# Router logits from rows not yet normalized, with seven unused products ahead of the first transposes

## The edit

The transposes read X1 in place of XH, so that the logits are sums over rows that are not normalized. VectorE puts the normalization in afterwards: logits times the row's root, plus minus mean times root times `w_sum`, plus `lgb`. `w_sum` is the column sum of `wr`, made by sixteen more products with a matrix of ones. Behind these stand seven products of ones with 512 columns of `wr` whose result nothing reads. ScalarE writes XH of a tile after that tile's copies. X1 is no longer scaled by ALPHA; at the end it is multiplied by ALPHA times the identity where the identity stood.

```diff
-                sp.wait_ge(x1_scaled, t + 1)
+                sp.wait_ge(x1_ready, t + 1)
                 sp.dma_start(x1_dram[t * P:(t + 1) * P, :], X1[:, t, :]).then_inc(x1_out, 16)
...
+            def keep_busy(count, width):
+
+                for _ in range(count):
+                    nc.tensor.matmul(bank[5][:, 0:width], ones, wr.rearrange("p k n -> p (k n)")[:, 0:width], start=True, stop=True)
+
...
             pe.wait_ge(wr_scaled, 1)
+            pe.wait_ge(shift_copied, 1)
+            for k in range(KD):
+                mm = nc.tensor.matmul(bank[3][:, 64:64 + NG + NE], ones, wr[:, k, :], start=(k == 0), stop=(k == KD - 1))
+            mm.then_inc(shift_out, 1)
+            keep_busy(7, S)
             for n in range(4 * TS):
                 t, q = divmod(n, 4)
                 if n >= 4:
                     pe.wait_ge(h_evac, n - 3)
                 if q == 0:
-                    pe.wait_ge(xh_ready, t + 1)
+                    pe.wait_ge(x1_ready, t + 1)
                 for i in range(4):
-                    mm = nc.tensor.transpose(bank[(0, 1, 6, 7)[n % 4]][:, i * P:(i + 1) * P], XH[:, t, (4 * q + i) * P:(4 * q + i + 1) * P], ident)
+                    mm = nc.tensor.transpose(bank[(0, 1, 6, 7)[n % 4]][:, i * P:(i + 1) * P], X1[:, t, (4 * q + i) * P:(4 * q + i + 1) * P], ident)
                 mm.then_inc(h_out, 1)
...
-            weighed(0, ident, X1b[:, 0, :], True)
-            weighed(1, ident, X1b[:, 1, :], True)
+            weighed(0, alpha_ident, X1b[:, 0, :], True)
+            weighed(1, alpha_ident, X1b[:, 1, :], True)
...
-            for t in range(TS):
-                act.wait_ge(x_rstd_ready, t + 1)
-                nc.scalar.activation(XH[:, t, :], X1[:, t, :], ACT.Identity, bias=nmean[:, t, :], scale=rstd2[:, t, :]).then_inc(xh_ready, 1)
-                act.wait_ge(xh_ready, t + 1)
-                nc.scalar.activation(X1[:, t, :], X1[:, t, :], ACT.Copy, scale=ALPHA).then_inc(x1_scaled, 1)
+            act.wait_ge(shift_out, 2)
+            nc.scalar.copy(w_sum, bank[3][:, 64:64 + NG + NE]).then_inc(shift_copied, 1)
+            for t in range(TS):
                 for q in range(4):
                     n = 4 * t + q
                     act.wait_ge(h_out, n + 1)
                     nc.scalar.copy(h2[:, n % 4, :], bank[(0, 1, 6, 7)[n % 4]][:, :]).then_inc(h_evac, 1)
+                act.wait_ge(x_rstd_ready, t + 1)
+                nc.scalar.activation(XH[:, t, :], X1[:, t, :], ACT.Identity, bias=nmean[:, t, :], scale=rstd2[:, t, :]).then_inc(xh_ready, 1)
...
-                after(v.scalar_tensor_tensor(X1[:, t, :], Z[:, t, :], rstd[:, t, :], lna_b[:, 1, :], ALU.mult, ALU.add))
+                v.scalar_tensor_tensor(X1[:, t, :], Z[:, t, :], rstd[:, t, :], lna_b[:, 1, :], ALU.mult, ALU.add).then_inc(x1_ready, 1)
+                dve.wait_ge(x1_ready, t + 1)
...
+            dve.wait_ge(lgb_ready, 1)
+            dve.wait_ge(shift_copied, 2)
+            dve.wait_ge(x_rstd_ready, TS)
+            row = lambda ap: ap.rearrange("p (o n) -> p o n", o=1)
+            after(v.tensor_tensor(lg_add, bc(nmean, P, TS, NG + NE), bc(row(w_sum), P, TS, NG + NE), ALU.mult))
+            after(v.tensor_tensor(lg_add, lg_add, bc(row(lgb), P, TS, NG + NE), ALU.add))
             dve.wait_ge(logits_out, 1)
-            dve.wait_ge(lgb_ready, 1)
-            br = lgb.rearrange("p (o n) -> p o n", o=1)
-            after(v.tensor_tensor(lg, bank[2][:, 0:TS * (NG + NE)].rearrange("p (t n) -> p t n", t=TS), bc(br, P, TS, NG + NE), ALU.add))
+            after(v.tensor_tensor(lg, bank[2][:, 0:TS * (NG + NE)].rearrange("p (t n) -> p t n", t=TS), bc(rstd2, P, TS, NG + NE), ALU.mult))
+            after(v.tensor_tensor(lg, lg, lg_add, ALU.add))
...
             for t in range(TS):
-                o = v.tensor_scalar_mul(diag0[:, t, :], ident, wtok[:, t, 0:1])
-            o.then_inc(diag_ready, 1)
+                v.tensor_scalar_mul(diag0[:, t, :], ident, wtok[:, t, 0:1])
+            v.tensor_scalar_mul(alpha_ident, ident, ALPHA).then_inc(diag_ready, 1)
```

More of the change, by code:

```diff
@@ L188, in build @@
         lgb = at(rt + 0.625, NG + NE)
+        w_sum = at(rt + 0.8, NG + NE)
+        lg_add = at(rt + 12.625, TS, NG + NE)
         gl = at(rt + 1, TS, NG)
@@ L263, in build @@
         sq = at(148, D)
+        alpha_ident = at(146.5, P)
         zsum_f, zneg, zvar, zroot = (at(146 + i / 16, TS, 1) for i in range(4))
@@ L385, in build @@
         diag_ready = sem("diag_ready")
-        x1_scaled = sem("x1_scaled")
+        x1_ready = sem("x1_ready")
         z_begun = sem("z_begun")
@@ L847, in _ @@
             mm.then_inc(counts_out, 1)
-            pe.wait_ge(shift_copied, 1)
+            pe.wait_ge(shift_copied, 2)
             for t in range(TS):
@@ L943, in _ @@
                     pe.wait_ge(z_summed, t - 1)
-                    weighed(t, ident, X1b[:, t, :], True)
+                    weighed(t, alpha_ident, X1b[:, t, :], True)
                 pe.wait_ge(token_rows_in[t], 16 + 64)
```

## What the kernel has to compute

```python
xl = _ln_affine(ALPHA * xl + mod_l[2][:, None, :] * mix_l, ln_a_g[i], ln_a_b[i])   # X1 of the kernel
hl = _modulate(_layernorm(xl), mod_l[3], mod_l[4])                                 # h * (1 + scale) + shift
...
p_g = jax.nn.softmax((h @ w_rg).astype(jnp.float32) + b_rg, axis=-1)               # 4 groups
wg, gidx = lax.top_k(p_g, 1)
logit_e = ((h @ w_re).astype(jnp.float32) + b_re).reshape(N, N_GROUPS, EXPERTS_PER_GROUP)
logit_in = logit_e[jnp.arange(N), gidx[:, 0]]                                      # 8 experts of the group
we, eidx = lax.top_k(jax.nn.softmax(logit_in, axis=-1), TOP_K)                     # 2 of them
...
(jax.nn.silu(xblk @ w_gate[e]) * (xblk @ w_up[e])) @ w_down[e]                     # per block of rows of one expert
...
xl = _ln_affine(ALPHA * xl + mod_l[5][:, None, :] * y_l, ln_f_g[i], ln_f_b[i])
```

## Baseline

| what | value |
| --- | --- |
| median of three runs | 1985.81 us (1985.76 to 1987.86) |
| the profiled execution: its time, its span | 1990.45 us, 1988.6 us |
| busy share of the span: PE, DVE, ACT, POOL | 85%, 41%, 21%, 14% |
| bytes moved | 508.50 MB, mean 256 GB/s |
| transposes and logits of the router (lines 837, 825), PE busy | 17.0 us and 28.1 us, between 1078 and 1123 us |
| last piece of the chain of waits | starts at 1979.57 us, 2.35 us long, VectorE |

### Profiler output for the unedited kernel

One profiled execution on the slowest core, in us unless ns is written; L12 is line 12 of the kernel. 1 busy time (PEld: TensorE's weight loads), 2 busy tenths in 40 slices (PEclk: granted clock), 3 DMA queues, 4 the chain that ended last, 5 costly groups with the idle time before them and its releaser, 6 DMA issues. The chain is left out here.

```text
span 1988.6 us, 26303 instructions
## 1 busy us (share of the span) xinstructions
PE 1692.6 (85%) x10002; PEld 989.7 (50%) x10003; DVE 815.4 (41%) x1050; ACT 410.5 (21%) x628; POOL 274.9 (14%) x320
## 2 busy tenths in 40 slices
PE   3779999999999989989996648759877939998894
PEld 0258888878877445568885612213222303332332
DVE  5067667632997058853327312102111202221225
ACT  0261123322244246642212200000000000000001
POOL 0000013310054000000003021102111202221110
PEclk9989999999999899999997579969887969999997
DMA  9957788832223330023204659989999999999946
GB/s 403 421 209 310 304 320 342 321 139 93 98 85 114 140 127 1 1 117 119 103 1 169 254 209 399 396 316 398 400 396 400 392 344 373 395 387 396 400 183 253
DMA packets 149131, 508.50 MB, mean 256 GB/s; under 512 B 11920, under 2 KB 11936, under 8 KB 114896
## 3 DMA queue, kind: packets, MB, share of 16 engines
q1 hardware_dynamic: 134096, 448.34, 58.3%
q10 hardware_dynamic: 5088, 35.71, 4.8%
q0 software_dynamic: 9888, 23.64, 3.3%
HBM read 485.07 MB, written 31.74 MB: 260 GB/s over the span
## 5 line engine op out<-in xcount | busy, mean ns | idle before, releaser
L886 PE MATMUL banks<-arena 128*32 128x512 f32 x3072 | 378.2, 641 | 126.5 <-DMA arena<-in_w_up 124.4
L886 PEld LDWEIGHTS banks<-arena 128*32 128x32 f32 x3072 | 98.4, 114 | 359.9 <-issue 357.0
L638 PE MATMUL banks<-lat_high,in_high 128*128 128x512 f32 x576 | 230.6, 400 | 19.8 <-DVE in_low L1207 10.3
L639 PE MATMUL banks<-lat_low,in_high 128*128 128x512 f32 x576 | 227.8, 396 | 0.0
L643 PE MATMUL banks<-lat_high,in_low 128*128 128x512 f32 x576 | 227.2, 394 | 0.0
L1548 DVE COPY arena<-banks 128x512 f32<-128x512 f32 x48 | 33.3, 693 | 448.5 <-PE banks L886 448.5
L907 PE MATMUL banks<-arena 128*32 128x512 f32 x1568 | 180.2, 599 | 1.8 <-DVE arena L1562 1.1
L1207 DVE TENSOR_TENSOR in_low<-arena,in_high 128x2048 fp32r<-128x2048 f32 x36 | 82.9, 2304 | 180.6 <-ACT in_high L984 180.6
L1235 DVE SCALAR_TENSOR_TENSOR arena<-arena 128x2048 f32<-128x2048 f32 x60 | 141.9, 2365 | 5.5 <-DMA arena<-in_w_mod 3.4
L638 PEld LDWEIGHTS banks<-lat_high,in_high 128*128 128x128 f32 x576 | 109.7, 190 | 40.9 <-DVE in_low L1207 12.3
L643 PEld LDWEIGHTS banks<-lat_high,in_low 128*128 128x128 f32 x576 | 109.4, 190 | 24.1
(11 more groups left out here) (293 smaller groups left out, 2170.1 us busy)
## 6 DMA issues: line engine op xcount, KB each, us to landing
arena<-in_w_mod SPq DMA_DIRECT2D x96, 1024.0 KB, 8.5
arena<-in_w_down SPq DMA_DIRECT2D x88, 1024.0 KB, 14.4
arena<-in_w_gate SPq DMA_DIRECT2D x88, 1024.0 KB, 14.8
arena<-in_w_up SPq DMA_DIRECT2D x88, 1024.0 KB, 15.0
arena<-in_w_in ACTq DMA_DIRECT2D x34, 1024.0 KB, 4.8
arena<-in_w_out SPq DMA_DIRECT2D x16, 1024.0 KB, 5.1
arena<-expert_rows SPq DMA_DIRECT2D x16, 512.0 KB, 10.4
arena<-in_x SPq DMA_DIRECT2D x4, 1024.0 KB, 10.3
```

The source lines that it names most:

```text
L638: nc.tensor.matmul(bank[u][:, :], hi, xh, start=first, stop=False)
L639: nc.tensor.matmul(bank[u][:, :], hi, xl, start=False, stop=False)
L886: mm = nc.tensor.matmul(bank[2][i * B:(i + 1) * B, :], xgT[:, k, :], WGU[s][:, c, n, kk * DE:(kk + 1) * DE], start=(k < 2), stop=(k >= KD ...
```

## Forecast, written ahead of the run

The prediction took a serial chain, not bytes or arithmetic, to bound the kernel where the change acts. Routing about 24 us earlier, less 1 us for the stores' tail, a gain of 23.5, gave 1962.3 us, range 1958.5 to 1967.

## Timing with the edit

Run time went down by 0.84%.

The changed kernel takes 1972.14 us, the median of seven runs (1969.02 to 1978.03), beside 1987.86 us for the kernel before in its seven. The ratio is 0.9916, with a 95% interval of 0.99 to 0.9933: some 16 us are gained, not the 23.5 that were forecast, and the time lies above the forecast range. The profiled execution took 1974.29 us, with a span of 1972.5.

The account below looks back on a forecast made before the run.

Parts of the forecast that it names:

- the routing hung on a serial chain: Between X1's last tile (1091.26) and VectorE's routing start (1122.57): ScalarE's tile-by-tile normalization, scaled copy and four copies bound the kernel.
- all behind it would move with it: From the routing on VectorE to the end: routing starts about 24 us earlier, and all that follows moves with it.
- the last logits would be in at 1097 to 1099.5: Last tile: third tile's normalization ends at 1093.7 on ScalarE, then four copies, some 2.5 us, and two groups of logits.
- two groups of logits, 1 to 2 us by either clock: TensorE's work behind ScalarE's four copies of the last tile, taken as 1 to 2 us at either clock level.
- the seven products lie in idle time: The seven products, like the scaled identity, were said to lie in idle time; no time was given for them.
- the tail of the stores would cost the scatters 1 us: Stores of normalized rows from about 1098, then 10 MB, some 29 us, meet the first slot scatters; 1 us off the gain.
- the routing might choose other experts and add a turn of the loop: Strongest way to slower: differently rounded logits add one turn of three blocks, +36.6 - 23.5, so 1999 us; slower had chance 0.02.

## Review

### Why the prediction was right in its direction and wrong in its size

**That the routing hung on a serial chain, and that all behind it would move with it: right.** The expected block move is there to 0.04 us: 46.08 us from the first routing reduction to the first expert products before the change, 46.04 after it, and 819.6 and 820.0 us from there to the end. The main cause of the gain is that the logits no longer wait for the normalized rows: from the end of the last X1 tile to the first reader of the logits it was 31.31 us and is 13.67. With the raw rows but without the seven products this lag was 18.02 us, and the ratio to the kernel before 0.9952; so 13.3 of the 17.6 us come from the raw rows, together with the shorter and reordered work of ScalarE that goes with them, and 4.35 from the products on top.

**That the last logits would be in at 1097 to 1099.5, some 24 us earlier: wrong, and this is the step that failed.** The prediction let ScalarE bound the last tile (normalization of the third tile, four copies) and put behind it "two groups of logits, 1 to 2 us by either clock". The first reader came at 1105.74. The term of two groups was mis-sized twice. (The prediction's own terms end at 1093.7 + 2.5 + 2 = 1098.2 at the latest; nothing in them stands for the rest up to 1099.5.)

- In number: six groups of logits stand behind the last X1 tile, not two, for the loop issues logits two groups late, and TensorE bounds the tile. With the logits of a tile issued at its end the lag fell from 13.67 to 10.90 us. ScalarE's last copy waited 1.87 us for TensorE's transposes. With the third normalization moved behind ScalarE's last copies, the first of these ran 0.82 us behind X1 and not 2.40, and the lag of 7.34 us was that of an execution, also at the full clock, with the normalization still ahead of them.
- In price: a group of logits takes 1.76 us at half the clock and 0.98 at the full one, so that six with four groups of transposes make some 13.4 or 7.1 us, and not "1 to 2 by either clock". The clock stood at 1.00 until about 1090 and at 0.50 from 1094 on. With four more of the unused products ahead of the third tile it stayed at 1.00 in the profiled execution, the lag was 7.34 us, and the median 1966.32. A second profiled execution at the full clock, that of the kernel with ScalarE's order moved and no product added, has the same 7.34. So the price of the clock is shown, and not what keeps it up. At the full clock the lag lies within the 5.7 to 8.2 us that the forecast left between the end of X1 (it took 1091.26, as before) and the last logits, but by luck: TensorE's ten groups fill it, not ScalarE.

The price could have been read before: the last three groups of logits of the kernel before stand in its timeline as one row.

```profile
1117.30 5.17 PE L825 MATMUL banks<-arena 128*128 128x36 f32 x24
```

That is 1.7 us a group, at the clock of 0.50 that the prediction itself quotes. Six such groups and four of transposes at 1.09, less the overlap of their records, would have put the logits at about 1105 and the time near 1970, by that estimate.

**That the seven products lie in idle time: right; that they need no term of their own: wrong.** They cost nothing visible, and they are worth 4.35 us of lag beside an execution whose last tile ran at half the clock, as the kernel without them shows (18.02 us, median 1977.65). At half the clock a tile's four groups take 4 x 2.45 = 9.8 us, while X1 comes every 7.6, so that without the products TensorE falls behind: its last idle time, 0.91 us, stands before the second tile. On the kernel before, the same products alone changed nothing (ratio 1.0, 0.9988 to 1.0012): there TensorE stood idle for 9.84 us behind them, and the transposes ran at half the clock.

**That the tail of the stores would cost the scatters 1 us: wrong, it cost nothing.** The scatters follow each other at the pace of before (0.96 us each with 0.30 between), although the transfer engines were still full when the first three ran (share 1.06 from 1130 to 1132, 0.97 to 1134), and the distance from the routing to the experts is unchanged.

**That the routing might choose other experts and add a turn of the loop: no turn was added.** The first expert products count 3072 records in both profiles, and the bytes moved are the same 508.50 MB.

The transposes ran at either level of the clock: four took 0.63 us at 1.00, after the seven products, and 1.09 us at 0.50. The Trainium skill, "TensorE: Matmul & The Clock Gate", section "Part 4: PE-mode transpose", says that the full clock does not engage for transposes; for these, which came behind other products, the measurement differs, and it decides. Whether transposes alone would raise the clock no run here shows.

### What to carry to other kernels

When a change takes a producer out of a chain, count again what the consumer still has to do behind the last input, group by group and at the clock that the rows show, for a pipelined loop keeps work of the tile before back until the next tile comes. A stretch whose records fill TensorE at a clock of 0.50 is a bound to be priced, not slack. Filler products paid here only where real work followed at once: the same seven gave 4.35 us of lag in one order of work, and nothing in the other, where 9.84 us of idle time stood behind them.

### What was not expected of the hardware

A TensorE that is busy without a gap can stay at the lower level of its clock: in the kernel without the seven products the stretch 1070 to 1074 has 4.00 us of records in 4.00, and so have 1090 to 1094 and 1094 to 1098, all at 0.50.

```profile
1070.00:1074.00 4.00, 4.00 (x21) 4.00 (x20) 3.93 (x7) 1.75 (x3) 1.60 (x1) 0.50 1.05 397
1090.00:1094.00 4.00, 4.00 (x22) 4.00 (x21) 3.96 (x4) 1.17 (x2) 2.44 (x3) 0.50 0.40 156
```

When the level changes is not fixed by the program. In the changed kernel the 16 products for the column sums ran at the full clock (3.76 us) and the last tile at half; in the execution with ScalarE's order moved, which does the same up to there, the same 16 products ran at half (7.04 us) and the last tile at full. TensorE's idle time just before the last tile doesn't decide it alone: with the logits of a tile issued at its end it was 0.39 us, and the clock fell (0.89 from 1086 to 1090, 0.50 from 1090 on); with ScalarE's order moved it was the same 0.39, and the clock stayed at 1.00. Why it falls in one execution and not in another stays open, and with it whether the four more products held it. The five times of the kernel with ScalarE's order moved, 1964.39 to 1975.23, are as far apart as this difference is worth (6.3 us of lag) and more; that the clock is the reason for their spread was not tested.
